# Preparing attention's q and k in the input projection, and running attention as one sequence of 64 tiles

**Profiler page.** How to read it: one execution, slowest core, us unless ns; L and a number is a source line. 1 busy time by engine, 2 the same in 40 slices (tenths; PEclk the granted TensorE clock), 3 DMA queues, 4 the chain that set the end, 5 groups by cost and what they waited for, 6 DMA issues and landing times. The chain is left out here.

```text
span 2824.4 us, 40896 instructions
## 1 busy us (share of the span) xinstructions
PE 2527.5 (89%) x12996; PEld 2117.1 (75%) x12996; DVE 1974.3 (70%) x2756; ACT 1656.0 (59%) x2755; POOL 690.6 (24%) x639
## 2 busy tenths in 40 slices
PE   7999999996883787878879987999999999997998
PEld 5878788775772575757768876888888888886886
DVE  3455546545665889898933547999999999996543
ACT  4637556463222676767732224888888888885442
POOL 0133322335112445454600101000000000002332
PEclk9999999998996898999989987999999999999999
DMA  5656667466774010000053434455555666214442
GB/s 176 212 186 217 233 214 242 154 208 242 272 258 127 23 38 20 27 8 12 9 207 142 149 141 143 149 189 197 186 200 183 235 235 241 114 45 148 135 143 90
DMA packets 187690, 434.42 MB, mean 154 GB/s; under 512 B 14880, under 2 KB 59040, under 8 KB 185504
## 3 DMA queue, kind: packets, MB, share of 16 engines
q1 hardware_dynamic: 155552, 299.44, 31.0%
q0 software_dynamic: 32000, 133.26, 12.8%
HBM read 311.48 MB, written 121.18 MB: 153 GB/s over the span
## 5 line engine op out<-in xcount | busy, mean ns | idle before, releaser
L2171 DVE TENSOR_TENSOR moe_wl<-moe_w,keep_wh 128x1024 fp32r<-128x1024 f32 x564 | 655.6, 1216 | 47.9 <-ACT keep_wh L2097 47.5
L2097 ACT ACTIVATE keep_wh<-moe_w 128x1024 fp32r (+1 forms) x564 | 565.1, 1053 | 62.3 <-PE moe_psU L2253 35.6
L1090 POOL TENSOR_SCALAR att_pr<-att_pr,att_coef 128x512 f32<-128x512 f32 (+3 forms) x160 | 232.1, 1465 | 237.6 <-DVE att_coef L1280 149.1
L606 PE MATMUL in_psM<-in_whi,in_hhi 128*128 128x512 f32 x640 | 256.4, 401 | 24.4 <-ACT in_hhi L373 14.1
L606 PE MATMUL in_psM<-in_wlo,in_hhi 128*128 128x512 f32 x640 | 253.7, 396 | 0.0
L606 PE MATMUL in_psM<-in_whi,in_hlo 128*128 128x512 f32 x640 | 253.3, 396 | 0.0
L1142 ACT ACTIVATE att_pr<-att_psS,att_nm 128x512 f32<-128x512 f32 (+3 forms) x320 | 196.5, 621 | 92.0 <-DVE att_nm L1257 89.9
L485 DVE TENSOR_TENSOR in_wlo<-in_wraw,in_whi 128x2048 fp32r<-128x2048 f32 (+1 forms) x64 | 136.1, 2126 | 138.1 <-ACT in_whi L381 138.1
L1385 PE MATMUL att_psS<-att_khi,att_qs 128*128 128x512 f32 (+3 forms) x320 | 146.0, 457 | 72.9 <-ACT att_pr L1142 69.8
L1257 DVE TENSOR_REDUCE att_nm<-att_psS 128x2 f32<-128x1024 f32 (+3 forms) x160 | 169.9, 1062 | 38.0 <-PE att_psS L1388 22.0
L2068 POOL DMA_INDIRECT moe_x<-xn_rows,keep_xidx x47 | 50.2, 1069 | 484.9 <-PE moe_psT L2245 473.9
(11 more groups left out here) (327 smaller groups left out, 6265.1 us busy)
## 6 DMA issues: line engine op xcount, KB each, us to landing
in_wraw<-w_in SPq DMA_DIRECT2D x48, 1024.0 KB, 6.6
moe_w<-w_gate SPq DMA_DIRECT2D x16, 2048.0 KB, 10.5
moe_w<-w_up SPq DMA_DIRECT2D x16, 2048.0 KB, 15.3
moe_w<-w_down SPq DMA_DIRECT2D x16, 2048.0 KB, 21.1
decayed<-in_o POOLq DMA_DIRECT2D x16, 1796.0 KB, 8.7
rec_qk<-decayed SPq DMA_DIRECT2D x16, 1796.0 KB, 8.3
y_rows<-moe_y POOLq DMA_DIRECT2D x47, 512.0 KB, 4.3
tok<-in_st POOLq DMA_DIRECT2D x80, 256.0 KB, 3.9
```

What stands on the lines that cost most here:

```text
L606: last = pe.matmul(out_, l, r, start=(k == 0 and i == 0), stop=(k == KD - 1 and i == 2))
L1090: pool.tensor_scalar(pr1[:, i % 3, cut], pr1[:, i % 3, cut], coef[:, i % 2, 1, j:j + 1], None, ALU.mult).then_inc(scaled, 1)
L2097: act.activation(wh[:, ring(t, n)], raw(n, slot), ACT.Copy).then_inc(wh_ok, 1)
L2171: dve.tensor_tensor(wl[:, ring(t, n)], raw(n, slot), wh[:, ring(t, n)].bitcast(F32), ALU.subtract).then_inc(wl_ok, 1)
```

**Old kernel.**

| what | value |
|---|---|
| time, median of 3 runs | 2821.44 us (2820.83 to 2823.2) |
| the profiled execution's own time, and its span | 2826.2 us, 2824.4 us |
| TensorE, VectorE, ScalarE, GpSimd busy, share of the span | 89%, 70%, 59%, 24% |
| window 250 to 275 us (projection): PE, VectorE, ScalarE busy | 24.35, 12.66, 21.35 us |
| window 650 to 700 us (end of the projection): PE, VectorE, ScalarE busy | 31.71, 24.70, 17.57 us of 50 |
| window 700 to 880 us (recurrence): PE, VectorE busy | 132.85, 117.73 us of 180 |
| window 905 to 927 us (head 0 prepared): PE, VectorE busy | 12.24, 17.10 us of 22 |
| means of squares in attention (L1234, VectorE) | 19.2 us in 16 |
| other half of the splits (L1251, q, VectorE) | 23.1 us in 32 |

**Reference program.**

```
z = rms_norm(h, mix_norm) @ w_in               # 1024 x 3584 columns
zq, zf, zi, zg, dq, dk, dv = split(z)          # 512 columns each
o_hgrn = hgrn2_mixer(zq, zf, zi, zg, ...)      # gated recurrence, 4 heads
q = rms_norm(dq per head and half of 64, q_gain) * 64 ** -0.5
k = rms_norm(dk per head and half of 64, k_gain)
probs = softmax(causal(q @ k.T))               # 4 heads x 2 halves
o_diff = (probs[:, :, 0] - lam * probs[:, :, 1]) @ v
h = h + concat(o_hgrn, rms_norm(o_diff, subln) * (1 - lam_init)) @ w_out
h = h + grouped_moe(...)                       # 16 experts, two a token
h = h + ple * sigmoid(h @ ple_gate)
```

**Patch.** q and k are prepared in the projection: each of the 32 tiles of dq and dk (4 groups, 2 slices, 4 tiles), once evicted, goes through squares (ScalarE), means (VectorE), logarithm and exponential (ScalarE), multiplication (VectorE), four transposes into one of the two PSUM banks that the transposes of x use (TensorE), a high part (ScalarE) and a low part (VectorE), and GpSimd stores both into a scratch tensor `qkT`. h is split one tile at a time in the last three slots of a group and the first of the next, and x's tiles of the next group come three slots apart in place of four. The recurrence's constants get semaphores of their own. Attention reads q and k from `qkT` by head, in two buffers, through GpSimd's queue, the first 512 columns of head 0 first; v is loaded by head; the tiles are numbered 0 to 63 through all heads, with no hardware loop.

```diff
-    norm_at = {g * GT + t: (g - 1) * NGRP + 7 + 4 * t for g in range(1, NG) for t in range(GT)}
+    norm_at = {g * GT + t: (g - 1) * NGRP + 7 + 3 * t for g in range(1, NG) for t in range(GT)}
...
+    for v, n in enumerate(item_at):
+        for stage, later in enumerate((1, 2, 4, 5)):
+            items.setdefault(n + later, []).append((stage, v))
...
+                def store_item(v):
+                    t, i, b = v // 8 * GT + v % GT, v // GT % 2, v % 2
+                    pool.wait_ge(c["qhi_ok"], v + 1)
+                    pool.dma_start(qkT[i, 0][:, :, t * P:(t + 1) * P], hi[:, b]).then_inc(qk_out[b], 16)
+                    pool.wait_ge(c["qlo_ok"], v + 1)
+                    pool.dma_start(qkT[i, 1][:, :, t * P:(t + 1) * P], lo[:, b]).then_inc(qk_out[b], 16)
...
-                    if g and t == 0:
-                        act.wait_ge(mm_ok, g * NGRP)
+                    if g:
+                        act.wait_ge(mm_ok, g * NGRP - GT + t + 1)
...
+                def item(stage, v):                              # ScalarE
+                    if stage == 0:
...
+                        act.activation(psX[:], item_tile(v), ACT.Square).then_inc(c["qsq_ok"], 1)
+                    if stage == 1:
...
+                        with_table("logs")
+                        act.activation(qln[:, v % 2], qms[:, v % 2], ACT.Ln, bias=eps[:], scale=1.0 / HD).then_inc(c["qln_ok"], 1)
...
+                        act.activation(qrs[:, v % 2], qln[:, v % 2], ACT.Exp, scale=-0.5).then_inc(c["qrs_ok"], 1)
+                    if stage == 2:
...
+                        act.activation(hi[:, v % 2], turned_item(v), ACT.Copy, scale=gcol[:, i:i + 1]).then_inc(c["qhi_ok"], 1)
...
-                        if n % NGRP == 0:
+                        if n == 0:
                             for t in range(GT):
-                                split_h(g, t)
+                                split_h(0, t)
+                        if n % NGRP > NGRP - GT and g + 1 < NG:
+                            split_h(g + 1, n % NGRP - (NGRP - GT) - 1)
+                        if n % NGRP == 0 and g:
+                            split_h(g, GT - 1)
...
+                def item(stage, v):                              # VectorE
+                    if stage == 0:
...
+                        dve.tensor_reduce(qms[:, v % 2], psX[:].rearrange("p (k d) -> p k d", d=HD), AX.X, ALU.add).then_inc(c["qms_ok"], 1)
+                    if stage == 1:
...
+                        dve.tensor_tensor(x_, x_, qrs[:, v % 2].unsqueeze(2).to_broadcast([P, 2 * NH, HD]), ALU.mult).then_inc(c["qn_ok"], 1)
+                    if stage == 2:
...
+                        dve.scalar_tensor_tensor(lo[:, v % 2], turned_item(v), gcol[:, i:i + 1], hi[:, v % 2].bitcast(F32),
+                                                 ALU.mult, ALU.subtract).then_inc(c["qlo_ok"], 1)
...
+                def turn_item(v):                                # TensorE, stage 2, ahead of the slot's matmuls
+                    pe.wait_ge(c["qn_ok"], v + 1)
...
+                    for h in range(NH):
+                        last = pe.transpose(turned_item(v)[:, h], item_tile(v)[:, h * P:(h + 1) * P], ident[:])
+                    last.then_inc(c["qT_ps"], 1)
...
-        qk = at.sb("qk", [P, 2, NT, P])
-        dup = at.sb("dup", [P, 2, NT, 2, 2, HD])
-        qs = at.sb("qs", [P, 2, S], F32R)
-        khi = at.sb("khi", [P, 2, S], F32R)
-        klo = at.sb("klo", [P, 2, S], F32R)
+        qs = at.sb("qs", [P, 2, 2, S], F32R)
+        khi = at.sb("khi", [P, 2, 2, S], F32R)
+        klo = at.sb("klo", [P, 2, 2, S], F32R)
...
+                def load(h, k, cut, sem):                        # GpSimd, attention
...
+                    pool.dma_start(dst[r * HD:(r + 1) * HD, h % 2, :, cut],
+                                   qkT[which, part].rearrange("(c d) h s -> d c h s", d=HD)[:, :, h, cut]).then_inc(sem, 16)
+
+                for k in range(6):
+                    load(0, k, slice(0, CK), qk_first)
+                for k in range(6):
+                    load(0, k, slice(CK, S), qk_in[0])
+                for G in range(T):
+                    if G // NT + 1 < NH and 5 <= G % NT <= 10:
+                        load(G // NT + 1, G % NT - 5, slice(0, S), qk_in[(G // NT + 1) % 2])
...
-                head(0, False)
-                with pe.Fori(1, NH - 1) as h:
-                    head(h, False)
-                head(NH - 1, True)
+                for G in range(T + 3):
+                    for j in range(4):
+                        if j < chunks(G):
+                            scores(G, j)
+                        if j < chunks(G - 3):
+                            turn_weights(G - 3, j)
+                        if 1 <= j and j - 1 < chunks(G - 3):
+                            times_values(G - 3, j - 1)
+                    if chunks(G - 3) == 4:
+                        times_values(G - 3, 3)
```

More of the change, by code:

```diff
@@ L174, in project_in @@
         o = at.sb("o", [P, GT, WIDE])
+        gcol = at.sb("gcol", [P, 2])
+        qms, qln, qrs = (at.sb(n, [P, 2, 2 * NH]) for n in ("qms", "qln", "qrs"))
+        hi = at.sb("hi", [P, 2, NH, P], F32R)
+        lo = at.sb("lo", [P, 2, NH, P], F32R)
+        psX = at.ps("psX")
         psT = [at.ps(f"psT{i}") for i in range(2)]
@@ L336, in _ @@
                         for part in range(2):
-                            if (n, part) in entry:
+                            if (n, part) in entry and n not in item_at:
                                 store(n, part)
+                    for stage, v in items.get(n, []):
+                        if stage == 3:
+                            store_item(v)
                     for u, p in phases.get(n, []):
@@ L451, in _ @@
                                 norm_stats(t)
+                    for stage, v in items.get(n, []):
+                        item(stage, v)
+                    if n < total:
                         evacuate(n)
@@ L610, in _ @@
                     transpose_x(t)
[L611 to L615, removed]
+                for n in range(max(items) + 1):
+                    if n < total:
+                        for t, at_ in turn_at.items():
+                            if at_ == n:
+                                transpose_x(t)
+                    for stage, v in items.get(n, []):
+                        if stage == 2:
+                            turn_item(v)
+                    if n < total:
+                        multiply(n)
 def recurrence(nc, parts, tok, out_norm, ident_in, masks_in, mix):
@@ L902, in _, with attention @@
                         levels(t, (3, 4))
-HD = 64
 CK = 512
 LAM_INIT = 0.8 - 0.6 * 1.0
[L910 to L914, removed]
+def attention(nc, tok, qkT, lam_q1, lam_k1, lam_q2, lam_k2, subln, ident_in, causal_in, mix):
+    NG4 = NH * NT // 4
+    T = NH * NT
+    units = [[min(CK, (G % NT + 1) * P - j * CK) for j in range(G % NT // 4 + 1)] for G in range(T)]
+    first = [sum(len(u) for u in units[:G]) for G in range(T)]
+    PER = sum(len(u) for u in units[:NT])
     with ExitStack() as stack:
@@ L991, in attention, with chunks, upto, long_rows @@
         gain_ok = at.sem("gain_ok")
[L992 to L1023, removed]
+        stored = [at.sem(f"stored{i}") for i in range(4)]
+        def chunks(G):
+            return len(units[G]) if 0 <= G < T else 0
+        def upto(G, j):
+            return first[G] + min(j + 1, len(units[G]))
+        def long_rows(G):
+            return sum(1 for u in units[:G] if len(u) > 1)
         with nc.Block(no_gpsimd_drain=True) as block:
@@ L1050, in _ @@
                 sp.dma_start(gain[:], subln.broadcast_to([P, P])).then_inc(consts_in, 16)
[L1051 to L1062, removed]
-                head(0, False)
-                with sp.Fori(1, NH - 2) as h:
-                    head(h, False)
[L1067 to L1070, removed]
+                load_v(0)
+                for m in range(NG4):
+                    if m % 4 == 0 and m // 4 + 1 < NH:
+                        sp.wait_ge(wT_ok, first[m * 4 + 4])
+                        load_v(m // 4 + 1)
+                    store(m)
+                for q in range(4):
                     sp.wait_ge(stored[q], 16 * NH)
@@ L1085, in head @@
-                def head(h, last):
-                    for i in range(NT):
-                        at.hold(pool, stat_ok, h * NT + i + 1)
-                        for j, w in enumerate(units[i]):
-                            cut = slice(j * CK, j * CK + w)
-                            pool.tensor_scalar(pr1[:, i % 3, cut], pr1[:, i % 3, cut], coef[:, i % 2, 1, j:j + 1], None,
-                                               ALU.mult).then_inc(scaled, 1)
-                        if not last and i in (8, 9):
-                            normalise_q(h + 1, i - 8)
@@ L1146, in take_weights, with exponentials @@
-                def take_weights(h, i, j):
-                    n, w = first[i] + j, units[i][j]
```

(157 more changed lines are left out.)

347 lines of the change are left out of this document (133 added, 214 removed).

**Effect.** Change in run time: -2.4%.

The changed kernel took 2753.02 us (median of 4 runs, 2751.12 to 2755.14) against 2822.32 us: a ratio of 0.9759, 95% interval 0.9748 to 0.9771, so 69.3 us faster.

What follows compares the result with a forecast made beforehand. TensorE was taken to bound the projection and VectorE to set the pace between first and last score. The sum 2821 + 23 - 35 - 75 = 2734 us was taken as 2735, between 2700 and 2770.

Steps and rivals of the forecast that it cites:

- The projection would end 23 us later: Projection, where TensorE is the limit: transposes and stretched slots, less the border gain, end it about 23 us later.
- 28 for 128 transposes: Projection: 32 tiles of q and k bring 128 transposes onto full TensorE; 20 to 40 us, likely 28.
- 15 for stretched slots: Projection: the last group and the slots of dq and dk should stretch by about 15 us.
- 20 for the holes at the group borders: Projection: splitting h tile by tile in the group before takes away about 20 us of 22 at the borders.
- Preparing head 0 would be replaced by about 15 us of loads: Start of attention: head 0's preparation goes, constants and first 512 columns must land, about 15 us; 35 us gained.
- relieved of 65 us of work: Attention, first to last score: three quarters of the preparation, 65 us of VectorE, lie there and cost 72 us.
- the head borders would add a few: Attention: the three head borders, where the pipeline empties, add a few us to 72, making 75 us gained.
- constants and the first 512 columns are all that attention must wait for: Start of attention: only constants and the first 512 columns were counted as having to land, about 15 us.
- It would end slower: Whole kernel: 2826 us if tiles stalled TensorE and attention gave back only 30 us; slower had chance 0.04.
- each tile held TensorE up for 2 us: Projection, slower case: every q or k tile stalls TensorE some 2 us and drops its clock, 70 us in all.
- the two-bank ring of scores: Attention, slower case: this ring gives back only 30 us.

**Why the prediction was right, and where it was off.**

The main cause of the 69.3 us is that the preparation of q and k left attention, where it stood on the path. With nothing else changed, leaving it out, its loads with it, for heads 1 to 3 of the old kernel took the time from 2823.2 to 2751.8 us, and the stretch between first and last score from 471.0 to 400.3. Preparing head 0 ahead of the first score cost another 35.4 us. The projection pays some 30 us for the same work, and splitting its input h one tile at a time over the borders between its groups of 512 tokens gives some 11 of that back.

- *The projection would end 23 us later: 28 for 128 transposes and 15 for stretched slots, less 20 for the holes at the group borders.* It ends 18.5 us later. Leaving the tiles' work out of the changed kernel gave 29.8 us back, where 43 were forecast; the border split by itself, in the old kernel, gave 11.4 (15.3 in the time), where 20 were. Both terms were too large, in opposite directions, and that their difference came out near is luck. The transposes are 20.2 us of TensorE; it waited another 15.0 us for their inputs, while its waits for the weights' low parts are 6.1 us where they are 13.4 without the tiles' work. (Of h's four tiles three are split ahead of a border and one behind it, not, as the forecast had it, all four ahead.) The border gave less than its hole because part of the wait on h turned into one on the weights' low parts (8.9 to 14.5 us). A tile takes 1.77 us of ScalarE and 2.13 of VectorE, forecast as 1.9 and 1.75.
- *Preparing head 0 would be replaced by about 15 us of loads, 35 us gained.* From the recurrence's last result to the first score 52.7 us became 17.3: 35.4 gained.
- *Between first and last score, where VectorE sets the pace, it would be relieved of 65 us of work, which cost 72 there, and the head borders would add a few: 75 us gained.* 61.2 were gained. The preparation was priced well: 70.7 us with it left out, and 4.8 for running the heads into each other (with the heads taken apart again the stretch grew from 409.8 to 414.6). VectorE is as full as it was, 81.34 of 90 us in the middle of a head where it was 80.66. What failed is the step before it, that constants and the first 512 columns are all that attention must wait for. The rest of head 0's q and k, and its v, must also land, and the first score starts the stretch without them: TensorE stood 17.83 us for v, and VectorE worked 6.09 of 29 us. Cutting those loads into pieces took the stretch to 395.4 us, 14.4 less, and the kernel to 2737.0. Put together, the three runs give 70.7 + 4.8 - 14.4 = 61.1 us, beside 61.2 measured. They also leave nothing for the hardware loop that the change removed: 414.6 us with the heads apart in straight code, less the 14.4, are 400.2, and the old kernel without the later preparation, its loop kept, took 400.3.
- *It would end slower if each tile held TensorE up for 2 us and the two-bank ring of scores gave back only 30.* TensorE waited three times for a tile, 15.0 us in all and all in the last group, and attention gave back all of the preparation.

The forecast gain, 87 us, was 12 above the 75.0 between the two profiled spans. The stretch of the scores gained 13.8 less than forecast, by the loads at its start; the projection lost 4.5 less and the start of attention gained 0.4 more; the stages that the change left as they were took 3.1 us more. The medians, 69.3 us apart, lie another 6 below.

**What to carry to other kernels.**

Work that the busiest engine of one stage does can be moved to a stage where it has idle time, and the price there is read from the engine that is full in that stage and from the last stretch, in which there is no slack left. When work ahead of a stage is removed, list all that the stage still needs in its first tiles, with sizes: the data that used to land behind the removed work becomes the new wait, and loading it in the order of its use gave 16 us here. Running heads into each other, which looks like the larger step in the code, was worth 5 us.

**What the runs showed of the hardware.**

The loads at the start of attention moved more slowly than those they replace. The first rows of the DMA view show the kernel before from 880 to 930 us, with its loads of q and k and of v, and then the changed kernel from 885 to 1000 us, with head 0's twelve loads of q and k and its v, and later head 1's (40 equal slices each; share in tenths, GB/s):

```profile
DMA  9999920011399999999950000000599994000000
GB/s 336 348 278 347 311 53 9 20 38 42 117 301 347 347 347 348 347 349 346 349 180 27 0 0 0 0 0 0 150 347 345 344 348 144 0 0 0 0 13 0
```

```profile
DMA  0022068999999999940001999999999997000000
GB/s 0 0 91 91 25 164 212 206 227 218 222 224 227 222 224 219 176 107 0 0 9 14 225 173 280 250 224 212 223 199 219 198 301 134 0 0 6 3 3 0
```

With the engines busy at 9 tenths in both, it is mostly 344 to 349 GB/s before and 206 to 227 after. The new loads of q and k go through GpSimd's queue and write 64 partitions each, the old ones went through SyncE's and wrote 128; no run here separates the two, and v's loads, to 128 partitions, are in both views. The Trainium skill's page "SBUF — State Buffer" (section "Door 1: The DMA port swizzle") says that the rate depends on how many of SBUF's 16 ports the partitions reach, that partitions 0 to 63, like 64 to 127, reach eight of them, and gives 196 GB/s for one load of 1 MiB to 64 partitions, 218 at the limit, and 328 for one to 128. The trace agrees in the main: 206 to 227 with loads to 64 partitions, at the most a little above the 218, and 344 to 349 with 128. Six of the twelve loads write partitions 0 to 63 and six 64 to 127, all on one queue, and the rate stays at 206 to 227.

v's first load, issued at 901.4, landed 34.5 us later, the longest of the four (20.8 to 34.5); before, they landed in 8.5 to 11.0. It is 1 MB on SyncE's queue beside 3 MB on GpSimd's, the last of which, issued at 904.8, landed 29.5 us later. The Trainium skill's page "DMA: Bandwidth & Descriptors" (section "SWDGE vs HWDGE vs iDMA") says that loads issued from GpSimd and from SyncE feed different queues inside each DMA engine and that the engine goes round between them. The trace agrees in that v lands at 935.9 us, as the last of the others do at 934.3; no run here has v's load on the other queue.

After a wait of 9.93 us TensorE's matmuls started 0.42 us apart from 637.9 to 642.7 us, and 0.23 from 643.1 on. The granted clock was 0.50 from 637 to 643 us and 1.00 from 643 to 650: its lower level, 1.2 GHz, for about 5 us. By an estimate from these rows, the wait and half of those 5 us, the wait cost some 12.4 us.
